# Scores of the last differential-attention group two tiles ahead, and the final normalisation inside the last expert item

### Which function is being tuned?

```python
def diff_map(q, k, v):
    sc = jnp.einsum("bhiqd,bhikd->bhiqk", q, k).astype(jnp.float32) * scale
    p = jax.nn.softmax(sc, axis=-1)
    a = (p[:, :, 0] - lam_full * p[:, :, 1]).astype(v.dtype)
    return jnp.einsum("bhqk,bhkd->bhqd", a, v)
...
xs = h[tok]
a = lax.ragged_dot(xs, w_gate, sizes)
u = lax.ragged_dot(xs, w_up, sizes)
y = lax.ragged_dot(jax.nn.silu(a) * u, w_down, sizes)
y = y * gate.reshape(-1)[order][:, None].astype(y.dtype)
return jnp.zeros_like(h).at[tok].add(y.astype(h.dtype))
...
xl = xl + mod_l[5] * y.reshape(b, s, d_model)
...
return rms_norm(xl, final_norm)
```

### What was edited?

Of the last attention group, tiles with an odd number keep their maps in buffers that the group no longer needs (`kT` and `V` of the other half of the double buffer). TensorE issues the scores of tile t+2 ahead of the product with V of tile t, VectorE takes the maxima of t+2 after combining t+1, and ScalarE the Exps of t+2 in turn t.

In the second layer only 14 items are fixed ones ahead of the 64-slot ones; the fifteenth, with 128 slots, is the last of all. Its slots in DRAM are set to zero beforehand. While it runs, the other items' rows are gathered for all 8 tiles, added to x, normalised and stored, and x itself is stored to `x_rows`. The 128 tokens of the last item are then read back from `x_rows`; their own rows are added by a product with a matrix that is one where two slots name the same token, and they are normalised and scattered over the output. The separate last stage is gone.

```diff
 FIXED = NE - 1
+FIRST = (FIXED, FIXED - 1)
...
                 pr = (flat[:, NTOK:2 * NTOK], sb(c, "df_second", [P, NTOK])[:, :])
+                spare = (kT[:, 0, :], V[:, 0, :, :].rearrange("p t n -> p (t n)"))
+                maps = lambda g, t: spare if isinstance(g, int) and g == GROUPS - 1 and t % 2 else pr
...
+                                if deep and n < 2:
+                                    pe.wait_ge(s_pre, (g * LT + t) * NC + m - (3 if n else 1))
                                 nc.tensor.matmul(S(m, n), qT[r, par, t * P:(t + 1) * P], kT[r, par, c0:c0 + w], start=True, stop=True).then_inc(s_S, 1)
...
+                    def last_group(g, par):
+                        for t in range(LT):
+                            if t == 0:
+                                scores(g, par, 1, (0, 1))
+                            elif t + 2 < LT:
+                                scores(g, par, t + 2, (0, 1), deep=True)
+                            pe.wait_ge(s_pT, (g * LT + t) * NR + 1)
+                            if t:
+                                out_transpose(g, t - 1)
+                            else:
+                                out_transpose(g - 1, LT - 1)
+                            transposes(g, t, 2)
+                            if t == 0:
+                                scores(g, par, 1, (2,))
+                                scores(g, par, 2, (0, 1), deep=True)
+                                pe.wait_ge(s_v, g * 3 + 3)
+                            elif t + 2 < LT:
+                                scores(g, par, t + 2, (2,))
+                            pv(g, par, t, False)
+                            if t == 0:
+                                scores(g, par, 2, (2,))
+                            if t + 1 < LT:
+                                pe.wait_ge(s_oT, g * LT + t)
+                                transposes(g, t + 1, 0)
+                                transposes(g, t + 1, 1)
...
-                    group(GROUPS - 1, 1, last=True)
+                    last_group(GROUPS - 1, 1)
...
+                            if last:
+                                if t == 0:
+                                    exps(g, 1)
+                                if t + 2 < LT:
+                                    exps(g, t + 2)
...
+                    def last_group(g):
+                        for t in range(LT):
+                            if t == 0:
+                                maxima(g, 1)
+                            if t + 1 < LT:
+                                combine(g, t + 1)
+                            if t + 2 < LT:
+                                maxima(g, t + 2)
+                            finish(g, t)
+                            scale_out(g, t)
...
+                    pair = ((x[:, LT, :], x[:, LT + 1, :]), (yr[:, 1, :], yr[:, 2, :]), (xg[:, 1, :], xg[:, 2, :]),
+                            (flat(0, 0), flat(0, 1)), (flat(0, 2), flat(0, 3)), (flat(1, 0), flat(1, 1)), (flat(1, 2), flat(1, 3)),
+                            (flat(2, 0), flat(2, 1)))
+                    freed = (0, 0, 0, 2, 2, 4, 4, 6)
+                    zrow, zjunk = flat(2, 2), flat(2, 3)
+                    same = aT[:, 0, P:2 * P]
+                    final_row = rows[:, 1, :]
+                    s_pair = [sem(c, f"y_in{n}") for n in range(LT)]
...
+                    if l == 1:
+                        sp.dma_start(final_row, a["final_norm"].partition_broadcast(P)).then_inc(s_nr, 16)
+                        sp.wait_ge(s_zero, 1)
+                        sp.dma_start(ys[SLOT0[l][F]:SLOT0[l][F] + P, :], yr[:, 2, :]).then_inc(s_zs, 16)
...
+                    if l == 1:
+                        e = sp.value_load(table[0:1, 63:64], min_val=0, max_val=NE - 1)
+                        for q in range(6):
+                            if q < 4:
+                                sp.wait_ge(s_gu, n * 8 + 2 * q + 2)
+                            else:
+                                sp.wait_ge(s_y, n * 8 + 4 * (q - 4) + 4)
+                            load_piece(sp, l, ring, p_in, e, q)
+                        for t in range(LT):
+                            sp.wait_ge(s_h, t + 1)
+                            sp.dma_start(grid_rows(out[0], t), pair[t][0]).then_inc(s_out, 16)
+                        sp.wait_ge(s_out, 16 * LT)
...
+                        if l == 1 and j == F - 2:
+                            nc.gpsimd.indirect_dma_start(out=xg[:, 1, :], out_offset=None, in_=h_dram,
+                                                         in_offset=bass.IndirectOffsetOnAxis(token[:, LASTB:LASTB + 1], 0)).then_inc(s_xz, 16)
...
+                        def pairs(t):
+                            if freed[t]:
+                                pool.wait_ge(s_gu, n * 8 + 8 + freed[t])
+                                pool.sem_inc(s_go, 1)
+                            for i in range(2):
+                                nc.gpsimd.indirect_dma_start(out=pair[t][i], out_offset=None, in_=ys,
+                                                             in_offset=bass.IndirectOffsetOnAxis(slots[:, t, i:i + 1], 0)).then_inc(s_pair[t], 16)
...
+                        def root(t):
+                            nc.gpsimd.tensor_scalar(std[:, t:t + 1], ss[:, t:t + 1], 1.0 / D, EPS, ALU.mult, ALU.add).then_inc(s_rs, 1)
+                            pool.wait_ge(s_rs, 2 * t + 1)
+                            nc.gpsimd.tensor_tensor(rstd[:, t:t + 1], std[:, t:t + 1], con[:, C_HALF:C_HALF + 1], ALU.pow).then_inc(s_rs, 1)
...
+                        pool.wait_ge(s_zs, 16)
+                        pool.wait_ge(s_zx, 4)
+                        pool.wait_ge(s_st, OLD_ST + stored(n))
+                        pool.sem_inc(s_go, 1)
+                        for t in range(3):
+                            pairs(t)
+                        for t in range(LT):
+                            if t + 3 < LT:
+                                pairs(t + 3)
+                            pool.wait_ge(s_ss, t + 1)
+                            root(t)
+                        pool.wait_ge(s_xs, 16 * LT)
+                        nc.gpsimd.indirect_dma_start(out=zrow, out_offset=None, in_=x_rows,
+                                                     in_offset=bass.IndirectOffsetOnAxis(token[:, LASTB:LASTB + 1], 0)).then_inc(s_back, 16)
+                        pool.wait_ge(s_zss, 1)
+                        root(LT)
+                        pool.wait_ge(s_zo, 1)
+                        pool.wait_ge(s_out, 16 * LT)
+                        nc.gpsimd.indirect_dma_start(out=out[0], out_offset=bass.IndirectOffsetOnAxis(at_zi[:, 2:3], 0),
+                                                     in_=zrow, in_offset=None).then_inc(s_fin, 16)
+                        pool.wait_ge(s_fin, 16)
...
+                    def last_item():
+                        pe.wait_ge(s_xT, turned(n + 1))
+                        for b in range(FB):
+                            if b % 2 == 0:
+                                pe.wait_ge(p_in[b // 2], n * 32 + 32)
+                            if b >= 2:
+                                pe.wait_ge(s_a, n * 8 + b - 1)
+                            for w in range(2):
+                                for k in range(KD):
+                                    m = nc.tensor.matmul(bank((b % 2) * 2 + w, 0, P), ring[:, b // 2, k, w * 256 + (b % 2) * P:w * 256 + (b % 2 + 1) * P],
+                                                         xT[:, k, P:2 * P], start=k == 0, stop=k == KD - 1)
+                            m.then_inc(s_gu, 1)
+                        pe.wait_ge(s_yr, n * 2)
+                        pe.wait_ge(s_a, n * 8 + 8)
+                        for h in range(2):
+                            pe.wait_ge(p_in[4 + h], n * 16 + 16)
+                            for f in range(FB):
+                                m = nc.tensor.matmul(bank(4 + h), aT[:, f, 0:P], ring[:, 4 + h, f, :], start=f == 0, stop=f == FB - 1)
+                            m.then_inc(s_y, 4)
+                        pe.wait_ge(s_zc, LAST_STEPS)
+                        for h in range(2):
+                            pe.wait_ge(s_yr, n * 2 + h + 1)
+                            nc.tensor.matmul(bank(6 + h), same, yr[:, 0, h * HALF:(h + 1) * HALF], start=True, stop=True).then_inc(s_my, 1)
...
+                    if l == 1:
+                        def silu(b):
+                            act.wait_ge(s_gu, n * 8 + b + 9)
+                            nc.scalar.activation(sg[:, b % 2, 0:P], bank((b % 2) * 2, 0, P), ACT.Silu).then_inc(s_sg, 1)
+                        def square(t):
+                            act.wait_ge(s_x, t + 1)
+                            nc.scalar.activation(pair[t][1], x[:, t, :], ACT.Square, accum_out=ss[:, t:t + 1]).then_inc(s_ss, 1)
+                            act.dma_start(x_rows[t * P:(t + 1) * P, :], x[:, t, :]).then_inc(s_xs, 16)
+                        for b in range(4):
+                            silu(b)
```

(152 more changed lines are left out.)

49 lines of the change are left out of this document (31 added, 18 removed).

### What did one profiled run look like?

How to read it: one execution, slowest core, us unless ns; L and a number is a source line. 1 busy time by engine, 2 the same in 40 slices (tenths; PEclk the granted TensorE clock), 3 DMA queues, 4 the chain that set the end, 5 groups by cost and what they waited for, 6 DMA issues and landing times. The chain is left out here.

```text
span 4088.6 us, 53611 instructions
## 1 busy us (share of the span) xinstructions
PE 3764.1 (92%) x22332; PEld 2856.9 (70%) x22332; DVE 1235.9 (30%) x3153; ACT 760.8 (19%) x1666; POOL 404.7 (10%) x396
## 2 busy tenths in 40 slices
PE   6999999998799999999958999999888799999994
PEld 3666766745667899998735666666645678999782
DVE  3233333422311112221144555555522301111113
ACT  2222323411000000000022333333311000000001
POOL 3000000023000000000031111011013000000003
PEclk7999999998899999999979999999988799999997
DMA  5468400102744467779640000000101758867996
GB/s 160 163 222 329 166 21 25 52 37 72 234 139 138 166 213 247 255 265 310 209 164 13 16 16 16 17 16 11 47 17 57 240 171 271 279 207 263 307 312 230
DMA packets 449109, 622.83 MB, mean 152 GB/s; under 512 B 25768, under 2 KB 343592, under 8 KB 442608
## 3 DMA queue, kind: packets, MB, share of 16 engines
q1 hardware_dynamic: 420360, 514.31, 38.2%
q0 software_dynamic: 20720, 78.32, 5.2%
q10 hardware_dynamic: 7800, 26.82, 1.8%
HBM read 547.04 MB, written 72.75 MB: 152 GB/s over the span
## 5 line engine op out<-in xcount | busy, mean ns | idle before, releaser
L1788 PE MATMUL ps<-item_xT,expert_ring 128*128 128x128 f32 (+9 forms) x7424 | 1083.5, 309 | 1.1 <-DVE item_xT L1881 1.1
L1788 PEld LDWEIGHTS ps<-item_xT,expert_ring 128*128 128x128 f32 x7424 | 1029.4, 192 | 57.4 <-issue 5.9
L1821 PE MATMUL ps<-item_aT,expert_ring 128*128 128x144 f32 (+8 forms) x2304 | 407.2, 332 | 0.0
L1947 DVE TENSOR_TENSOR item_aT<-item_silu,ps 128x128 f32<-128x128 f32 (+9 forms) x232 | 76.8, 331 | 989.8 <-ACT item_silu L1856 989.8
L1821 PEld LDWEIGHTS ps<-item_aT,expert_ring 128*128 128x128 f32 x2304 | 358.1, 192 | 25.0 <-issue 1.4
L1856 ACT ACTIVATE item_silu<-ps 128x128 f32<-128x128 f32 (+9 forms) x232 | 72.4, 312 | 1192.3 <-PE ps L1788 1192.3
L730 PE MATMUL ps<-hT,w_group 128*128 128x512 f32 (+1 forms) x704 | 254.7, 515 | 0.4 <-PEq L295 0.4
L375 PE MATMUL ps<-hT,oT 128*128 128x512 f32 x576 | 253.4, 600 | 1.4 <-PEq L980 0.7
L1072 PE MATMUL ps<-hT,w_group 128*128 128x512 f32 (+1 forms) x576 | 232.4, 546 | 0.4 <-PEq L295 0.4
L1696 POOL DMA_INDIRECT gathered<-h_rows,slot_tokens x49 | 50.4, 1029 | 1597.7 <-PE ps L1735 1591.9
L375 PEld LDWEIGHTS ps<-hT,oT 128*128 128x128 f32 x576 | 109.7, 192 | 136.0 <-issue 136.0
(11 more groups left out here) (249 smaller groups left out, 3852.3 us busy)
## 6 DMA issues: line engine op xcount, KB each, us to landing
expert_ring<-in_expert_w_gate SPq DMA_DIRECT2D x128, 1024.0 KB, 5.2
expert_ring<-in_expert_w_up SPq DMA_DIRECT2D x128, 1024.0 KB, 8.3
expert_ring<-in_expert_w_down SPq DMA_DIRECT2D x64, 2048.0 KB, 9.7
oT<-in_mod_w SPq DMA_DIRECT2D x40, 1024.0 KB, 6.4
slot_out<-rows POOLq DMA_DIRECT2D x9, 4096.0 KB, 38.6
w_group<-in_w_qkv SPq DMA_DIRECT2D x48, 512.0 KB, 3.8
slot_out<-item_y ACTq DMA_DIRECT2D x32, 512.0 KB, 7.4
h_rows<-hr SPq DMA_DIRECT2D x18, 512.0 KB, 2.6
```

The lines of the kernel that those rows point to most:

```text
L1788: m = nc.tensor.matmul(gub(j, b, w), ring[:, b // 2, k, w * 256 + (b % 2) * P:w * 256 + (b % 2 + 1) * P], xT[:, k, 0:C], start=k == 0, sto ...
L1821: m = nc.tensor.matmul(yb(j, d), ring[:, 4 + d // 4, f, (d % 4) * P:(d % 4 + 1) * P], aT[:, f, 0:C], start=f == 0, stop=f == FB - 1)
L1947: nc.vector.tensor_tensor(aT[:, b, 0:C], sg[:, b % 2, 0:C], gub(j, b, 1), ALU.mult).then_inc(s_a, 1)
```

### What were the times without the change?

| what | before |
|---|---|
| time, median of 3 | 4091.78 us (4086.15 to 4092.93) |
| the profiled execution's own time | 4090.6 us |
| its span | 4088.6 us |
| PE busy | 3764.1 us (92%) |
| DVE busy | 1235.9 us (30%) |
| ACT busy | 760.8 us (19%) |
| POOL busy | 404.7 us (10%) |
| DMA traffic over the span | 622.83 MB, 152 GB/s |
| mean granted TensorE clock | 0.953 |

### What happened to the run time?

The kernel now needs 0.79% less time.

The changed kernel takes 4057.79 us (median of 4, 4054.0 to 4063.32) against 4088.97 us for the kernel before (4 runs, 4085.48 to 4092.93): 31.2 us less, a ratio of 0.9921 with a 95% interval of 0.9909 to 0.9933. The profiled execution took 4054.0 us with a span of 4052.2, the fastest of the four, so the two traces differ by 36.4 us.

A forecast was written before the change was run, and what follows sets the result against it. Two stretches, not TensorE's arithmetic, bound the end: engines taking turns in the last attention group, and the last item with the stage behind it. 13 plus 24 is 37 us saved: 4055 us, 8 times in 10 between 4038 and 4070.

The forecast's parts named there:

- 13 us were given to attention: Last attention group: six or seven tiles gain 2 us each, about 13 us.
- 24 to the end: Last item and last stage: the end comes 20 to 30 us earlier instead of 36, summed as 24.
- the two periods in the sum: Last attention group: time per 128-query tile, 11 to 12 us before and near 9.2 after.
- the forecast's own two rows: Last attention group before: Exps of successive tiles begin at 2962.35 and 2974.52, read as about 12 us apart.
- the ring: Last attention group: VectorE and ScalarE taking turns at maxima, Exps, combining and hand-overs set a period near 9.2 us.
- The last item comes last and takes the final stage in: End: a 128-token item comes last, TensorE still ends near 4037 to 4042, the last stage's work runs beside it.
- The DMA engines fill up: Last item: about 340 GB/s is full; an estimated 21 MB takes about 62 us from the item's start at 3995.
- what is left behind the last item: After TensorE's end: gated rows, shared product, adds, Square, root, scaling, scattered store; some 15 us if nothing queues.
- 12 us for x coming back late: Last item: full DMA queues return x late, so the end is 20 to 30 us earlier instead of 36.
- TensorE's end: Last item: with the 128-token item last, TensorE still ends near 4037 to 4042.
- the way to a slower kernel: Gathers behind weights stall the last item, read-back waits for all stores, second maps gain nothing: 4105 us; slower 0.03.
- the likeliest case: Whole kernel: 37 us saved, 4055 us; faster by over 0.2% with 0.93.

The follow-up runs named there:

- both runs with idle time filled: Unread 512-column products in the last attention group: three per tile in the kernel before, 4080.66 us; one per tile but the first in the changed kernel, 4053.3 us.

### Why was the prediction right, with two sizes wrong?

The forecast was 4055 us, 34 us faster than the later median of before or 37 by its own sum; 31.2 us were measured. The total is right because two errors cancelled: 13 us were given to attention and 24 to the end, and the traces show 21.3 and 14.5, the parts run alone 16.9 and 12.6.

- **The main cause.** Attention's last group gives the larger part: with its change alone the kernel took 4074.91 us against 4091.85, with the end's change alone 4079.29, and in the traces the two stretches shrank by 21.3 and 14.5 us. Its tiles follow one another every 8.84 us on average instead of 12.33. At a clock held at 1.00 the new order takes 49.19 us for six tiles and the old one 63.55, so 14.4 us are the order itself: VectorE no longer waits for scores that TensorE could only begin after the transposes.
- **The step that failed in attention: the two periods in the sum.** The forecast took 11 to 12 us before and 9.2 after, 2 us for each tile. Before, every one of the six took 11.76 to 13.02 us, 12.33 on average, and the forecast's own two rows, 2962.35 and 2974.52, are 12.17 apart; only the tile ahead of the six, still at a full clock, took 10.59. Afterwards the ring closes in 8.20 us at a full clock. The forecast put 3.4 us for the maxima, 3.1 for the Exps and 2.1 for combining and added 0.4 to 0.6 for hand-overs; from start to start they take 3.44, 2.83 and 1.93 us with the hand-overs in them. And the clock was not in the sum at all. Before, TensorE was busy for 69% of that stretch and its granted clock averaged 0.82. Three products in each of seven tiles, put where TensorE idles and read by nothing, held it at 1.00 and made the old kernel 11.2 us faster. The new order keeps TensorE busier (83%, clock 0.90), and 6.6 of its 21.0 us come from that (4 to 7 us over all traces). The Trainium skill's page "TensorE: Matmul & The Clock Gate", section "What's actually happening", has it that the throttled state is the default and that activity releases it; in both runs with idle time filled the clock stayed at 1.00, which agrees with that.
- **The last item comes last and takes the final stage in: right.** TensorE's work stayed (3764.1 and 3765.5 us busy), the barrier and the 46 us stage behind it are gone.
- **The DMA engines fill up: right.** 21 MB in 62 us were forecast at a limit of 340 GB/s; 22.7 MB moved in the 60 us from 3972. They ran at 350 GB/s with weights and up to 420 with gathers and stores, and were full for about 53 us. Taking the 4.2 MB of stores of x away shortened the stretch from the 64-slot item to the end from about 80.7 to 71.8 us, 8.9 us. Issuing the same gathers earlier gained nothing (81.9 us): the last one went out 3.8 us sooner and landed 0.5 us later.
- **The step that failed at the end: what is left behind the last item.** The forecast let TensorE end 42 to 47 us after its last item began, put 15 us behind it, and charged 12 us for x coming back late, so that the end lay 70 us after the item's start at 3995. Measured from the gating that starts this stretch, it lay 80.7 us after it. The last gather landed after 54.3 us, and behind it all steps are serial: 6.1 us for sum, Square and root, 7.8 for the read-back of x, 5.1 for adds, Square, root and scaling, 7.3 for the scattered store with its wait, together 26.3. The forecast's list of what is left behind does not have the read-back.
- **TensorE's end: wrong, but not what cost the time.** Its down product ended after 60 us, not 42 to 47, since VectorE's products for it stand in line behind sums that wait for late gathers, and TensorE stood for 7.25 us at once. The forecast had named this as the way to a slower kernel and left it out of the likeliest case. But the chain to the end does not go through it: its shared product was done at 4033.52, and VectorE waited until 4039.79 for x. With the same gathers issued earlier it ended after 57.5 us and the stretch was no shorter (81.9 us).
- **The way to a slower kernel.** A third of it happened (TensorE stalls behind gathers). The read-back did not wait for the stores of x: GpSimd issued it 0.18 us after its last root, at 4031.99. And the second map buffers do gain: the parts do not depend on each other, 16.9 and 12.6 us alone against 31.2 together.

### What carries over to other kernels?

A stage that is hidden beside another is limited by the sum of their traffic, and a store that only carries data past an item (4.2 MB here) costs 8.9 us once the queues are full: count megabytes over the window before counting engine time. Then add up what must follow the last transfer, step by step, with every read-back in it (26.3 us here), and do not count it from TensorE's end. Where a ring of small engines leaves TensorE idle (31% of the time here), work out the period at both clock levels, because a shorter ring can also lift the clock (from 0.82 to 0.90 here).

### What did the hardware show that was not expected?

Products that compute nothing made the old kernel 11.2 us faster: 21 of them, of 512 columns, spread over seven tiles, raised the mean clock from 0.82 to 1.00.

In full DMA queues TensorE had gaps that the trace gives to nothing it waited for. In the kernel with early gathers, while the DMA share was 1.03, it crawled through the fifth and sixth blocks of gate and up columns. Its timeline:

```profile
4001.68 0.49 PE L1929 MATMUL ps<-item_xT,expert_ring 128*128 128x128 f32 x3 [1.15 <-issue]
4003.80 0.98 PE L1929 MATMUL ps<-item_xT,expert_ring 128*128 128x128 f32 x2 [1.62 <-issue]
4005.25 0.37 PE L1929 MATMUL ps<-item_xT,expert_ring 128*128 128x128 f32 x1 [0.48 <-issue]
4006.66 0.37 PE L1929 MATMUL ps<-item_xT,expert_ring 128*128 128x128 f32 x1 [1.04 <-issue]
4008.05 0.37 PE L1929 MATMUL ps<-item_xT,expert_ring 128*128 128x128 f32 x1 [1.02 <-issue]
```

The changed kernel has a short one, 1.14 us up to 3990.91, at a share of 1.03. Nothing in these runs shows the cause.

The stretch between the output projection and the gating of the 64-slot item has the same instructions in all changed kernels and took 977 to 984 us: 2994.39 to 3971.54 is 977.2 in the changed kernel, 2992.61 to 3976.85 is 984.2 without the stores of x. That is most of the scatter in the whole times, and why the end is judged by its own stretch here.
